# Forgetting attention: scaling the probabilities ahead of transposition instead of spreading inverse row sums over the output

## What was changed

The row sums are inverted block by block, and VectorE multiplies a block's probabilities by them in place, in the step after the block's exponential: behind the evacuation of the second score piece of the next block (of the first, where there is only one). The transposes wait for that multiply instead of the exponential. The diagonals on GpSimd, the two spreading matmuls per pair, the matrix of ones for them, and the scaling of the gate go. The pair's inverse (128 x 2) becomes two of 128 x 1, and the row sums rotate through three buffers instead of two pairs.

```diff
         @block.gpsimd
...
-            for x, qs, qt, _, J, jm in steps():
-                if J is not None:
-                    pool.wait_ge(rr_d, J + 1)
-                    nc.gpsimd.tensor_tensor(dg[:, :, :], ident[:, :].unsqueeze(1).broadcast_to([P, QB, P]),
-                                            rr[:, J % 2, :].unsqueeze(2).broadcast_to([P, QB, P]), ALU.mult).then_inc(dg_d, 1)
-                    pool.wait_ge(dg_d, 2 * J + 1)
-                    if J:
-                        pool.wait_ge(r_done, J)
-                    nc.gpsimd.tensor_copy(dg_hi[:, :, :], dg[:, :, :]).then_inc(dg_d, 1)
-                    pool.wait_ge(dg_d, 2 * J + 2)
-                    nc.gpsimd.tensor_tensor(dg_lo[:, :, :], dg[:, :, :], dg_hi[:, :, :].bitcast(F32), ALU.subtract).then_inc(dgl_d, 1)
-                    pool.wait_ge(dgl_d, J + 1)
+            for x, *_ in steps():
...
         @block.tensor
...
                             if n == QB * (j + 1) - 1:
                                 last.then_inc(o_done, 1)
-                                pe.wait_ge(dgl_d, J + 1)
-                                nc.tensor.matmul(OUT[J % 2][1], ones_r[:, :], dg_hi[:, :, :].rearrange("p a n -> p (a n)"), start=True, stop=False)
-                                nc.tensor.matmul(OUT[J % 2][1], ones_r[:, :], dg_lo[:, :, :].rearrange("p a n -> p (a n)"),
-                                                 start=False, stop=True).then_inc(r_done, 1)
                     if qt is not None and p < pieces[qt]:
                         g, q = first[qt] + p, qt % NQ
                         if p == 0:
-                            pe.wait_ge(p_done, qt + 1)
+                            pe.wait_ge(pn_d, qt + 1)
...
         @block.scalar
...
-                    if J >= 2:
-                        act.wait_ge(rr_d, J - 1)
+                    if qs >= NB:
+                        act.wait_ge(rr_d, qs - NB + 1)
                     nc.scalar.activation(sc[:, qs % NB, 0:w], sc[:, qs % NB, 0:w], ACT.Exp, bias=nm[:, qs % NB:qs % NB + 1],
-                                         accum_out=rs[:, J % 2, qs % QB:qs % QB + 1]).then_inc(p_done, 1)
+                                         accum_out=rs[:, qs % NB:qs % NB + 1]).then_inc(p_done, 1)
...
         @block.vector
...
+            def normalise(qn):
+                w, b = (qn % NQ + 1) * P, qn % NB
+                dve.wait_ge(p_done, qn + 1)
+                nc.vector.reciprocal(rr[:, b:b + 1], rs[:, b:b + 1]).then_inc(rr_d, 1)
+                dve.wait_ge(rr_d, qn + 1)
+                nc.vector.tensor_scalar(sc[:, b, 0:w], sc[:, b, 0:w], rr[:, b:b + 1], None, ALU.mult).then_inc(pn_d, 1)
...
                 if jm is not None:
-                    dve.wait_ge(r_done, jm + 1)
                     dve.wait_ge(g_in[jm % 2], 16 * (jm // 2 + 1))
-                    nc.vector.tensor_tensor(gate[:, jm % 2, :], gate[:, jm % 2, :], OUT[jm % 2][1], ALU.mult).then_inc(gr_d, 1)
-                    dve.wait_ge(gr_d, jm + 1)
                     dve.wait_ge(o_done, jm + 1)
...
                     if p == pieces[qs] - 1:
                         dve.wait_ge(s_used, first[qs + 1])
                         nc.vector.tensor_reduce(nm[:, b:b + 1], mx[:, b, 0:pieces[qs]], axis=AX.X, op=ALU.max, negate=True).then_inc(nm_d, 1)
-                if jr is not None:
-                    dve.wait_ge(p_done, QB * (jr + 1))
-                    if jr >= 2:
-                        dve.wait_ge(dg_d, 2 * (jr - 1))
-                    nc.vector.reciprocal(rr[:, jr % 2, :], rs[:, jr % 2, :]).then_inc(rr_d, 1)
+                    if p == min(1, pieces[qs] - 1) and qs:
+                        normalise(qs - 1)
+                if x == NS_:
+                    normalise(NS_ - 1)
```

More of the change, by code:

```diff
@@ L64, in make_constants @@
     ones = g.sb("ones", [P, P])
-    ones_r = g.sb("ones_r", [P, P], F32R)
     ident_b = g.sb("ident_b", [P, P], BF16)
@@ L81, in pool @@
                                 base=0, pattern=[[-1, P]], channel_multiplier=1).then_inc(made, 1)
-        nc.gpsimd.tensor_copy(ones_r[:, :], ones[:, :]).then_inc(made, 1)
         yield
     def pe(pe):
-        pe.wait_ge(made, 8)
+        pe.wait_ge(made, 7)
         yield
-    return dict(ident=ident, ones=ones, ones_r=ones_r, ident_b=ident_b, mask_b=mask_b), Work(1, [(0, 1)], dict(pool=pool, pe=pe))
+    return dict(ident=ident, ones=ones, ident_b=ident_b, mask_b=mask_b), Work(1, [(0, 1)], dict(pool=pool, pe=pe))
 class Work:
@@ L580, in fox_attention @@
 def fox_attention(nc, const, banks, zT, cT, bT, v_out, staging, output, chunk0, last_rows, cleared_late):
-    ident, ones_r, ident_b, mask_b = (const[n] for n in ("ident", "ones_r", "ident_b", "mask_b"))
+    ident, ident_b, mask_b = (const[n] for n in ("ident", "ident_b", "mask_b"))
     QB, NB, LAG, CK = 2, 3, 2, 4
@@ L596, in fox_attention @@
     S_BANKS, T_BANKS = banks[0:4], banks[4:6]
-    OUT = [(banks[6 + n][:, 0:QW], banks[6 + n][:, QW:2 * QW]) for n in range(2)]
+    OUT = [banks[6 + n][:, 0:QW] for n in range(2)]
     with ExitStack() as s:
@@ L608, in fox_attention @@
         mx, nm = c.sb("mx", [P, NB, 4]), c.sb("nm", [P, NB])
-        rs, rr = c.sb("rs", [P, 2, QB]), c.sb("rr", [P, 2, QB])
-        dg = c.sb("dg", [P, QB, P])
-        dg_hi, dg_lo = (c.sb(n, [P, QB, P], F32R) for n in ("dg_hi", "dg_lo"))
+        rs, rr = c.sb("rs", [P, NB]), c.sb("rr", [P, NB])
         raw_in = [[c.sem(f"{n}_loaded{u}") for u in range(2)] for n in "qk"]
@@ L624, in fox_attention @@
         s_done, s_used, nm_d, p_done = (c.sem(n) for n in ("scores_done", "scores_used", "maxima_ready", "exp_done"))
-        t_done, tc_d, rr_d = (c.sem(n) for n in ("p_transposed", "pT_copied", "row_inverse_ready"))
-        dg_d, dgl_d, r_done, o_done = (c.sem(n) for n in ("diagonals_made", "diagonals_split", "inverse_spread", "pv_done"))
-        gr_d, mix_d = c.sem("gate_scaled"), c.sem("mix_ready")
+        t_done, tc_d, rr_d, pn_d = (c.sem(n) for n in ("p_transposed", "pT_copied", "row_inverse_ready", "p_normalised"))
+        o_done, mix_d = c.sem("pv_done"), c.sem("mix_ready")
         cleared_late.close()
@@ L641, in steps @@
                        divmod(x - LAG - QB, QB) if LAG + QB <= x < NS_ + LAG + QB else None,
-                       pair(LAG), pair(LAG + 2 * QB))
+                       pair(LAG + 2 * QB))
         def splits(x):
@@ L711, in _ @@
             beside = Beside(ahead, "sp", sp)
-            for x, qs, qt, product, jr, jm in steps():
+            for x, qs, qt, product, jm in steps():
                 for n, h, ch in splits(x - 1) if x else []:
@@ L755, in _ @@
         def _(pe):
-            for x, qs, qt, product, _, _ in steps():
+            for x, qs, qt, product, _ in steps():
                 n_parts = max(1, parts(qs, qt))
@@ L798, in _ @@
                             vn = chunk0.v[:, n * P:(n + 1) * P] if h == 0 and n < 4 else v[:, h % 2, n * P:(n + 1) * P]
-                            last = nc.tensor.matmul(OUT[J % 2][0][:, c0:QW], vn, pT[:, J % 2, n, c0:QW],
+                            last = nc.tensor.matmul(OUT[J % 2][:, c0:QW], vn, pT[:, J % 2, n, c0:QW],
                                                     start=(n == 0), stop=(n == QB * (j + 1) - 1))
@@ L828, in _ @@
             beside = Beside(ahead, "act", act)
-            for x, qs, qt, _, _, _ in steps():
+            for x, qs, qt, *_ in steps():
                 if qt is not None:
@@ L840, in _ @@
                 if qs is not None:
-                    J, w = qs // QB, (qs % NQ + 1) * P
+                    w = (qs % NQ + 1) * P
                     act.wait_ge(nm_d, qs + 1)
-                    if J >= 2:
-                        act.wait_ge(rr_d, J - 1)
+                    if qs >= NB:
+                        act.wait_ge(rr_d, qs - NB + 1)
                     nc.scalar.activation(sc[:, qs % NB, 0:w], sc[:, qs % NB, 0:w], ACT.Exp, bias=nm[:, qs % NB:qs % NB + 1],
-                                         accum_out=rs[:, J % 2, qs % QB:qs % QB + 1]).then_inc(p_done, 1)
+                                         accum_out=rs[:, qs % NB:qs % NB + 1]).then_inc(p_done, 1)
                 for n, h, ch in splits(x):
@@ L861, in _ @@
             beside = Beside(ahead, "dve", dve)
-            for x, qs, qt, _, jr, jm in steps():
+            def normalise(qn):
[4 more added lines that the diff above has]
+                nc.vector.tensor_scalar(sc[:, b, 0:w], sc[:, b, 0:w], rr[:, b:b + 1], None, ALU.mult).then_inc(pn_d, 1)
+            for x, qs, qt, _, jm in steps():
                 if jm is not None:
-                    dve.wait_ge(r_done, jm + 1)
                     dve.wait_ge(g_in[jm % 2], 16 * (jm // 2 + 1))
-                    nc.vector.tensor_tensor(gate[:, jm % 2, :], gate[:, jm % 2, :], OUT[jm % 2][1], ALU.mult).then_inc(gr_d, 1)
-                    dve.wait_ge(gr_d, jm + 1)
                     dve.wait_ge(o_done, jm + 1)
@@ L870, in _ @@
                         dve.wait_ge(mix_out[jm % 2], 16 * (jm // 2))
```

(2 more changed lines are left out.)

## What the kernel has to compute

```python
c = jnp.cumsum(lf, axis=1)                                    # running log of the forget gate
s = jnp.einsum('bqhd,bkhd->bhqk', q_i, k) * scale             # 128 queries at a time
s = s + (c_i[..., :, None] - c_keys[:, :, None, :])           # decay
s = jnp.where(kpos[None, :] <= qpos[:, None], s, -jnp.inf)    # causal
p = jax.nn.softmax(s, axis=-1)
mix = jnp.einsum('bhqk,bkhd->bqhd', p, v)
...
b = jnp.concatenate([mix, xo], axis=-1) * jax.nn.silu(gate)
```

## Baseline

| | value |
|---|---|
| median of 3 runs | 3397.34 us (3393.98 to 3401.5) |
| the profiled execution | 3399.65 us, span 3398.1 us |
| TensorE (PE) busy | 3258.4 us, 96% of the span |
| VectorE (DVE) busy | 1301.5 us, 38% |
| ScalarE (ACT) busy | 1096.0 us, 32% |
| GpSimd (POOL) busy | 438.5 us, 13% |
| mean granted TensorE clock | 0.983 |
| 1455 to 2056 us: PE, DVE, ACT, POOL busy | 585.34, 322.44, 348.33, 155.96 us |

### Its profile

How to read it: one execution, slowest core, us unless ns; L and a number is a source line. 1 busy time by engine, 2 the same in 40 slices (tenths; PEclk the granted TensorE clock), 3 DMA queues, 4 the chain that set the end, 5 groups by cost and what they waited for, 6 DMA issues and landing times. The chain is left out here.

```text
span 3398.1 us, 51383 instructions
## 1 busy us (share of the span) xinstructions
PE 3258.4 (96%) x19697; PEld 2785.7 (82%) x19697; DVE 1301.5 (38%) x2583; ACT 1096.0 (32%) x2154; POOL 438.5 (13%) x643
## 2 busy tenths in 40 slices
PE   7999999899999999989999999997999999996999
PEld 7999999777777777878888887886999888785887
DVE  4331223233232215545555553233222246655332
ACT  3112232122232224455655563112223244112211
POOL 3310000101111112222222220000000012221000
PEclk9999999999999999999999999998999999997999
DMA  5444533579889974443232315333333544756431
GB/s 160 131 131 134 162 111 118 157 218 299 290 281 316 303 219 136 126 128 87 85 90 87 94 60 177 109 92 102 112 111 101 163 131 144 231 166 207 131 109 55
DMA packets 409346, 514.96 MB, mean 152 GB/s; under 512 B 50791, under 2 KB 298088, under 8 KB 407679
## 3 DMA queue, kind: packets, MB, share of 16 engines
q1 hardware_dynamic: 386263, 443.96, 42.0%
q0 software_dynamic: 22848, 67.78, 6.2%
HBM read 387.78 MB, written 124.22 MB: 151 GB/s over the span
## 5 line engine op out<-in xcount | busy, mean ns | idle before, releaser
L390 ACT ACTIVATE z_st_p<-bank 128x352 f32<-128x352 f32 (+3 forms) x325 | 168.4, 518 | 654.1 <-PE bank L365 653.8
L365 PE MATMUL bank<-h00hi,w_hi_p 128*128 128x352 f32 x984 | 325.0, 330 | 5.1 <-DVE h00lo L1124 3.6
L365 PE MATMUL bank<-h00hi,w_lo_p 128*128 128x352 f32 x984 | 317.0, 322 | 0.0
L365 PE MATMUL bank<-h00lo,w_hi_p 128*128 128x352 f32 x984 | 316.7, 322 | 0.0
L1694 PE MATMUL bank<-w_hi_o,b_hi_o 128*128 128x512 f32 x748 | 292.6, 391 | 13.5 <-DVE w_lo_o L1626 13.5
L1696 PE MATMUL bank<-w_lo_o,b_hi_o 128*128 128x512 f32 x748 | 292.6, 391 | 0.0
L1695 PE MATMUL bank<-w_hi_o,b_lo_o 128*128 128x512 f32 x748 | 292.5, 391 | 0.0
L799 PE MATMUL bank<-pT_fa,v_fa 128*128 128x256 f32 x1092 | 275.8, 373 | 1.9 <-DVE mix_fa L871 0.7
L365 PE MATMUL bank<-h01hi,w_hi_p 128*128 128x512 f32 x656 | 274.1, 418 | 0.0
L365 PE MATMUL bank<-h01hi,w_lo_p 128*128 128x512 f32 x656 | 258.3, 394 | 0.0
L365 PE MATMUL bank<-h01lo,w_hi_p 128*128 128x512 f32 x656 | 257.3, 392 | 0.0
(11 more groups left out here) (317 smaller groups left out, 6658.0 us busy)
## 6 DMA issues: line engine op xcount, KB each, us to landing
k_raw_sf<-in_cache_fox_k SPq DMA_DIRECT2D x128, 512.0 KB, 5.4
v_raw_sf<-in_cache_fox_v POOLq DMA_DIRECT2D x128, 512.0 KB, 5.9
z<-z_st_p SPq DMA_DIRECT2D x112, 512.0 KB, 2.8
w_raw_p<-in_fox_w_in SPq DMA_DIRECT2D x80, 512.0 KB, 5.2
b_raw_o<-bT SPq DMA_DIRECT2D x32, 768.0 KB, 6.3
w_raw_p<-in_pool_w_in SPq DMA_DIRECT2D x48, 512.0 KB, 5.0
out<-tok_p SPq DMA_DIRECT2D x64, 256.0 KB, 4.2
w_raw_o<-z SPq DMA_DIRECT2D x62, 256.0 KB, 2.8
```

What stands on the lines that cost most here:

```text
L365: last = nc.tensor.matmul(bank[:, 0:width], wt[:, u, k, :], h[:, k, at0:at0 + width], start=(m == 0), stop=(m == MM - 1))
L390: nc.scalar.activation(z_st[0:rows_t, t % 2, at0:at0 + width], bank[0:rows_t, 0:width], tiles[t][2]).then_inc(z_read, 1)
```

## Timing with the edit

The kernel needs nearly the same time, 0.23% more.

The change makes the kernel slower: 3405.32 us (median of 12 runs, 3403.4 to 3409.22) against 3398.03 us (12 runs, 3393.98 to 3401.97). The ratio is 1.0023 with a 95% interval of 1.0016 to 1.003.

A forecast was written before the change was run, and what follows sets the result against it. The prediction took TensorE to bound the attention stage, busy 74.33 of 75 us. Its sum was 3397 - 20.5 (removed matmuls) + 3 (first blocks and tail) = 3380 us, range 3371 to 3391 us, faster 0.83.

The forecast's parts named there:

- The price of the two removed matmuls: Attention stage, end of each of 64 query pairs: removing two spreading matmuls from TensorE saves 0.32 us a pair, 20.5 us.
- VectorE's added work: Attention stage: one multiply per block, estimated 130 us over 128 blocks, less 26.9 us gate scaling; busy about 54 of 75 us.
- one whole step later, 4.7 us on average: Transposes use the multiply's result a whole step later, 4.7 us on average (600 us in 128 steps).
- VectorE's share of busy time allows the work: Attention stage: VectorE, busy 40 of 75 us, takes added work free as long as no TensorE instruction waits for it.
- The way to the other side: VectorE waits for the exponential, evacuates scores late; TensorE waits 0.3 us in 128 steps, 38 us: 3415 us; slower 0.06.
- The 3 us taken off for the start and the end: Attention stage: 3 us taken off the gain for the first blocks, whose steps are short, and the longer tail.

## Looking back

### Why the prediction was wrong

The prediction was 3380 us, 17 us faster; the kernel became 7.3 us slower (3405.32 against 3398.03 us, ratio 1.0023, interval 1.0016 to 1.003).

The main cause: TensorE's transposes now wait for a multiply that comes late in VectorE's in-order queue, and this returns the whole gain. With the multiply done at its place in full, but into a tile that nobody reads, so that only TensorE's wait for it was gone, the kernel took 3385.0 us: the wait is worth 20.3 us. With no multiply at all it took 3377.44 us: keeping VectorE busy with it costs another 7.6 us. So -20.5 + 7.6 + 20.3 = 7.4 us. The three add up by construction, as they are steps between the same four medians, and each is uncertain by some us. The steady heads, from one to the next, bear them out: 73.55 us before, 71.15 without the multiply, 72.19 with it into the unread tile, 74.62 with the change.

- The price of the two removed matmuls, 0.32 us a pair read from the starts of the matmuls around them, 20.5 us in all, was nearly right: without them and without the multiply a steady head took 2.40 us less, 0.30 us for each of its 8 pairs. That the whole kernel took just 20.5 us less than before is partly luck: in the profiles the attention stage gained 17.7 us, and the rest lay outside it.
- VectorE's added work was put at an estimated 130 us for the multiplies and its busy time at about 54 of 75 us (by its own terms, 40 + (130 - 26.9) / 8 = 53). The multiplies took less, 0.29 us at 128 keys to 1.29 us at 2048, and VectorE was busy 48 of 75 us. An engine busy two thirds of the time still made the bound engine wait.
- The step that failed is that the transposes use the multiply's result "one whole step later, 4.7 us on average", taken as enough slack. The average hides the short steps. In a steady head of 74.62 us the waits all fall at blocks of 512, 640, 896 and 1152 keys, and for the 640-key block the row sums were ready at 1693.60 us, TensorE wanted the scaled block at 1695.36 and got it at 1696.71. Of those 1.76 us of room the multiply needs 0.55, but it stood behind a query split that waits for ScalarE, two score evacuations and a maximum. Where the next block has two score pieces, as in three of the four, "behind the second piece" means behind all of VectorE's scores of that step. Read from the starts of the matmuls, the waits cost about 3.5 us a head (74.62 - 71.15 = 3.47 by the heads), against 2.40 us gained there. With one more step between the multiply and the transposes, and all else kept, the kernel took 3388.15 us, 17.2 us less than the change.
- That VectorE's share of busy time allows the work, so that added work is free there, missed a second cost: the multiply stands ahead of the next block's last score piece, so that block's maximum and exponential are late, and behind them ScalarE's copies, for which TensorE waits once a head (0.8 us in the run with the unread tile). Over eight heads this makes 6.4 of the 7.6 us.
- The way to the other side that the prediction named (VectorE standing at the multiply for the exponential, so that scores are evacuated late) had the right engine and the wrong wait: VectorE waited for exponentials only 9.5 us in the whole stage, and in the middle heads TensorE never waited for a score bank. It waited for the multiply itself. With the multiply cut to 128 keys, most at 0.29 us, the kernel still took 3392.6 us, 15.2 us over the one without it, and the longest wait of a steady head was still 1.30 us (1.35 in the change): the place in the queue makes it late about as much as the length.
- The 3 us taken off for the start and the end had about the right size, but they do not decide anything: in the profiles the attention stage grew by 9.3 us, of which 6.4 lie between the first and the last 2048-key exponential (1517.78 to 2035.00 us before, 1519.59 to 2043.22 after) and 2.9 at its start and end.

### What to carry to other kernels

Before an operation is put between two engines that pass blocks to each other, its slack has to be read at the shortest steps, from the instant its input is ready to the instant its result is wanted, and by what stands ahead of it in its engine's queue; neither an average step nor a busy share shows that. If the work is to go there, give its consumer one more step of lag and one more buffer: here that turned 7.3 us lost into about 10 us gained (3388.15 against 3397.91 us; in the profiles 7.4 of them in the attention stage, 1449.49 to 2044.82 us against 602.71). The price of removed work was nearly right when read from the starts of neighbouring instructions, so a missing gain was to be looked for in new waits.

### What the runs showed of the hardware that was not expected

VectorE and GpSimd slowed each other where their work overlapped. With GpSimd's diagonals gone, the unchanged decay row of VectorE over 512 columns took 481 ns on average instead of 750, and over 2048 columns 1280 instead of 1562. Conversely GpSimd's unchanged split of the keys took 1301 ns before, 1571 with the multiply in VectorE's queue, and 1295 in the run without the multiply:

```profile
L882 DVE TENSOR_SCALAR decay_fa<-c_bc_fa 128x512 f32<-128x512 f32 x7 | 5.3, 750 | 0.0
...
L737 POOL TENSOR_TENSOR k_lo_fa<-w_raw_o,k_hi_fa 128x512 fp32r<-128x512 f32 x31 | 40.3, 1301 | 47.6 <-ACT k_hi_fa L827 47.2
```

```profile
L732 POOL TENSOR_TENSOR k_lo_fa<-w_raw_o,k_hi_fa 128x512 fp32r<-128x512 f32 x31 | 48.7, 1571 | 493.4 <-ACT k_hi_fa L807 493.4
...
L865 DVE TENSOR_SCALAR decay_fa<-c_bc_fa 128x512 f32<-128x512 f32 x7 | 3.4, 481 | 0.0
```

```profile
L732 POOL TENSOR_TENSOR k_lo_fa<-w_raw_o,k_hi_fa 128x512 fp32r<-128x512 f32 x31 | 40.1, 1295 | 476.4 <-ACT k_hi_fa L807 476.4
```

The fences are groups of the kernel before, of the kernel after, and of the run without the multiply. The Trainium skill, "SBUF — State Buffer", section "Who interferes with whom", says that such a VectorE operation can hold the pair of ports that it shares with GpSimd for its whole length, and that the other one waits. The traces agree that the overlap does it, in both directions. In the kernel before, six of the seven 512-column decay rows started while GpSimd was splitting a diagonal and took 794 to 798 ns; the seventh met nothing and took 479. At 2048 columns seven took 1598 to 1607 ns and the one that met nothing 1280, so the decay rows of before overstated the multiply. In the other direction, the runs with the multiply into the unread tile and without it differ by the multiply alone, and GpSimd's split took 1568 against 1295 ns. In these pairs the one that started second was lengthened: a split that started 0.24 us after a 1792-column multiply took 2.05 us, while the multiply kept its 1.15 us; in the kernel with one more step, a 768-column multiply that started 0.38 us after a split took 1.33 us instead of 0.62, while the split kept its 1.29 us. That the ports are the cause was only argued.

The start of the stage after the attention differs too. Busy time by stretch, first the kernel before, then the kernel after (the third number from the end is the granted clock):

```profile
2050.00:2055.00 5.00, 2.61 (x14) 2.14 (x13) 2.32 (x3) 0.00 (x0) 0.00 (x0) 0.96 0.08 26
2055.00:2060.00 5.00, 4.12 (x10) 3.27 (x11) 3.40 (x4) 2.94 (x3) 0.00 (x0) 0.50 0.21 47
```

```profile
2060.00:2065.00 5.00, 2.12 (x11) 1.64 (x10) 2.96 (x3) 1.95 (x3) 0.00 (x0) 1.00 0.10 31
```

Before, the output stage began at half the clock (0.50, the 1.2 GHz level) after TensorE had been busy 2.61 of the 5 us up to 2055; after the change it began at the full clock. In all four experiments it began at the full clock too, also in the run without the multiply, where TensorE had been busy 2.79 of the 5 us up to 2035. From its first matmul to the end of the span it took 1342.2 us before (3398.1 - 2055.89) and 1340.3 us after (3403.5 - 2063.23); in the experiments it took 1340.0 to 1340.7 us. In these two profiles that hides about 2 us of the attention stage's loss; why the clock held in one and not in the other was not tested.
